# Thirteen products of ones with ones between the first conv units, and one key eviction moved ahead of a softplus

### Which function is being tuned?

```
hn = rms_norm(h, norm1[i])
proj = hn @ w_in[i]
u_conv, u_pool, q, k, v, gates = jnp.split(proj, splits, axis=-1)
y_a = conv_module(u_conv, ...)            # GLU, causal 31-tap depthwise conv, layer norm, silu, matmul
y_b = pool_mixer(u_pool, ...)
y_c = stick_breaking_attention(q, k, v) @ w_attn_out[i]
g = jax.nn.sigmoid(gates).reshape(b, l, N_BRANCH, D_MODEL)
h = h + (g[:, :, 0] * y_a + g[:, :, 1] * y_b + g[:, :, 2] * y_c) @ w_o[i]
h = h + gated_conv_mlp(rms_norm(h, norm2[i]), w_up[i], ffn_dw_w[i], ffn_dw_b[i], w_down[i])
```

### Which lines change?

Behind the first halves of units 0, 1 and 2 TensorE does 1, 1 and 6 further products of `ones` with `ones`, behind the second halves 1, 1 and 3, thirteen in all, into the statistics bank like the ten at the start. And the eviction of the last but one key unit in the list, (2, 2), stands behind its own unit instead of the next one; in that place it comes ahead of the step `scores`.

```diff
+FILL_HALF = (1, 1, 6)
+
+FILL_REST = (1, 1, 3)
@@ first_stage
-            late = HELD_EVAC_AFTER if key in s.HELD else units.index(key) + KEY_EVAC_LATER
+            late = HELD_EVAC_AFTER if key in s.HELD else units.index(key) + (KEY_EVAC_LATER if key != keys[-2] else 0)
             if min(late, len(units) - 1) == i:
                 after[name].append(("evac", key))
@@ TensorE's program
             e.wait_ge(consts_set, 1)
-            for _ in range(WARM_UPS):
-                e.matmul(psum[:, STAT_BANK, 0:P], ones[:, :], ones[:, :], start=True, stop=True)
+
+            def fill(n):
+
+                for _ in range(n):
+                    e.matmul(psum[:, STAT_BANK, 0:P], ones[:, :], ones[:, :], start=True, stop=True)
+
+            fill(WARM_UPS)
@@
             for u in range(HALVED):
                 own_unit(u, UNITS[u], slice(0, KC // 2))
+                fill(FILL_HALF[u])
             for step in STEPS:
@@
                     elif u < HALVED:
                         own_unit(u, name, slice(KC // 2, KC))
+                        if u < len(FILL_REST):
+                            fill(FILL_REST[u])
```

### What did one profiled run look like?

One profiled execution on the slowest core, in us unless ns is written; L12 is line 12 of the kernel. 1 busy time (PEld: TensorE's weight loads), 2 busy tenths in 40 slices (PEclk: granted clock), 3 DMA queues, 4 the chain that ended last, 5 costly groups with the idle time before them and its releaser, 6 DMA issues.

```text
span 346.8 us, 6120 instructions; the slowest of 8 cores (342.9 to 346.8 us)
## 1 busy us (share of the span) xinstructions
PE 336.9 (97%) x2472; PEld 317.9 (92%) x2472; DVE 173.6 (50%) x367; ACT 151.8 (44%) x279; POOL 100.5 (29%) x75
## 2 busy tenths in 40 slices
PE   7699999999999999999999999999999999999994
PEld 7699999999999988888886999999999999999992
DVE  1167578996881423444454581166665234323432
ACT  1146665111134724555654103376555545454534
POOL 3002550502262021000000131155666544554420
PEclk9699999999999999999999999999999999999999
DMA  6999999655418613344300499999999999990001
GB/s 158 308 326 312 334 326 326 198 180 178 129 17 292 237 60 123 127 151 160 110 2 0 132 298 318 335 347 346 285 320 346 328 350 334 308 361 27 2 0 60
DMA packets 20763, 74.13 MB, mean 214 GB/s; under 512 B 2304, under 2 KB 2560, under 8 KB 20352
## 3 DMA queue, kind: packets, MB, share of 16 engines
q1 hardware_dynamic: 20592, 73.50, 64.8%
q10 hardware_dynamic: 144, 0.26, 0.2%
HBM read 73.22 MB, written 0.52 MB: 213 GB/s over the span
## 4 chain that ended last, share of the span: by engine, by line
PE 94%; DMA 3%; ACT 1%; SPq 1%; DVE 0%; issue 0%; ACTq 0%
PE psum L1468 25%; PE psum L1253 18%; PE psum L1225 9%; PE psum L1227 8%; PE psum L1226 8%; PE psum L1444 4%; PE psum L1486 3%; PE psum L1492 3%; PE psum L1488 3%; DMA raw<-weights 3%; PE psum L1383 2%; PE psum L1298 2%; PE psum L1417 2%; PE psum L1369 1%; PE psum L1405 1%; PE psum L1346 1%
## 5 line engine op out<-in xcount | busy, mean ns | idle before, releaser
L1468 PEld LDWEIGHTS psum<-hn_normed,raw 128*128 128x128 f32 x672 | 78.3, 190 | 1.7
L1468 PE MATMUL psum<-hn_normed,raw 128*128 128x130 f32 x672 | 78.6, 274 | 0.0
L712 POOL TENSOR_TENSOR slab_lo<-raw,slab_hi 128x1024 fp32r<-128x1024 f32 x24 | 56.8, 2367 | 52.7 <-ACT slab_hi L869 52.7
L1253 PE MATMUL psum<-xg,raw 128*128 128x130 f32 (+2 forms) x384 | 50.3, 290 | 3.5 <-DMA raw<-weights 3.5
L1253 PEld LDWEIGHTS psum<-xg,raw 128*128 128x128 f32 x384 | 48.8, 199 | 4.3 <-DMA raw<-weights 4.2
L1189 DVE SCALAR_TENSOR_TENSOR acc<-psum,cols,acc 128x128 f32<-128x128 f32 x48 | 16.8, 351 | 47.5 <-ACT acc L900 47.5
L900 ACT ACTIVATE acc<-psum,cols 128x128 f32<-128x128 f32 x48 | 19.2, 450 | 23.3 <-PE psum L1468 23.3
L1225 PE MATMUL psum<-x_hi,wk_hi 128*128 128x256 f32 (+1 forms) x80 | 25.0, 313 | 0.0
L869 ACT ACTIVATE slab_hi<-raw 128x1024 fp32r<-128x1024 f32 x24 | 24.9, 1042 | 0.0
L1226 PE MATMUL psum<-x_lo,wk_hi 128*128 128x256 f32 (+1 forms) x80 | 24.3, 303 | 0.0
L1227 PE MATMUL psum<-x_hi,wk_lo 128*128 128x256 f32 (+1 forms) x80 | 24.3, 303 | 0.0
(11 more groups left out here) (198 smaller groups left out, 637.2 us busy)
## 6 DMA issues: line engine op xcount, KB each, us to landing
raw<-weights SPq DMA_DIRECT2D x115, 512.0 KB, 9.1
early_raw<-weights SPq DMA_DIRECT2D x12, 512.0 KB, 13.6
x_past<-x_past SPq DMA_DIRECT2D x2, 1024.0 KB, 15.0
raw<-weights SPq DMA_DIRECT2D x6, 256.0 KB, 8.3
x_past<-x_past SPq DMA_DIRECT2D x1, 1088.0 KB, 17.0
final_g<-final_norm SPq DMA_DIRECT2D x1, 512.0 KB, 7.3
x_past<-x_past SPq DMA_DIRECT2D x1, 384.0 KB, 11.0
own_block<-x_own SPq DMA_DIRECT2D x1, 324.0 KB, 3.5
```

What stands on the lines that cost most here:

```text
L712: e.tensor_tensor(slab_lo[j % SPLITS][:, :], raw_of(("down", j))[:, :, :].rearrange("p k n -> p (k n)"), slab_hi[j % SPLITS][:, :].bitcast ...
L1253: last = e.matmul(psum[:, unit_bank(u), 0:TC - t0], w[:, k, :], xg[:, k, t0:TC], start=k == 0, stop=k == KC - 1)
L1468: last = e.matmul(psum[:, UP_BANKS[j % 3] + which, 0:T], w[:, k, :], normed[:, k, :], start=k == 0, stop=k == KC - 1)
```

### How fast was the old version?

| | before |
|---|---|
| median of three runs | 349.58 us |
| profiled execution, its own time | 348.92 us |
| its span, slowest core (core 2) | 346.8 us |
| spans of the eight cores | 342.9 to 346.8 us |
| TensorE matmul busy | 336.9 us (97%) |
| weight load, VectorE, ScalarE, GpSimd busy | 317.9, 173.6, 151.8, 100.5 us |
| share of TensorE in the chain that ended last | 94% |
| share of DMA in that chain | 3% |
| DMA moved | 74.13 MB, mean 214 GB/s |

### Did it help?

The kernel needs nearly the same time, 0.23% less.

The changed kernel took 348.01 us in the median of 21 runs, the kernel before, run in turn with it, 348.95: ratio 0.9977, 95% interval 0.9966 to 0.9987. That is 0.9 us less, where 0.9 had been forecast on a median that was itself 0.6 us too high (349.58 of three runs, 348.95 of 21). Within the 0.5% that had been named as no change, but clear of the noise. The eviction delivered its part as worked out, and the products kept the clock as worked out, but what they brought did not come the way the sum said, as the experiments show.

The account below looks back on a forecast made before the run. The slowest core bounds the time, cores differing only ahead of the first value tile. Clock gain, products' cost and 0.42 for the eviction left cores 6 and 7 slowest at 345.9 us: 0.9 less, 348.7 from 349.58; range 347.4 to 350.2.

Parts of the forecast that it names:

- the sum: Core by core, clock gain, products' cost and eviction added up: slowest then core 6 or 7 at 345.9 us, 0.9 less.
- The eviction: Ahead of the first value tile: moving the (2, 2) eviction into VectorE's idle time gains 0.42 us on every core.
- The next thing late: Ahead of the first value tile: GpSimd's last low part of the value weights, ready at 123.31, 1.65 us early.
- Price and cover of the products: Gaps of units 0 to 2: 0.22 us a product; first eight hidden, five later ones 1.1 us, partly taken by waits.
- The fear for core 5: Core 5, second half unit to unit 3: twelve products, 2.6 us, in 1.49 of slack; up to 1.1 us late.
- The clock stays up: About 12 to 20 us: with the gaps filled, TensorE keeps its upper clock level; given 0.9.
- What the clock gives back: Core 2, ahead of the second pool unit: 3.0 us faster records, but start only 23.60 to 22.4, gain 1.2 us.
- The time around the span: Outside the slowest core's span: execution time less span, 2.1 us, carried unchanged into the forecast.
- The clock falling all the same: Rival, second halves on core 2: clock falls and five products cost 2.1 us there; time 351.3 us, chance 0.09.
- Cores of a pair in step: Rival, gate 21's weights: cores 4 and 5 pay 1.4 us as 6 and 7 do; 349.5 us, chance 0.22.
- the rival in which this wait does not come back: Gate 21's wait on cores 6 and 7 absent, core 0 sets the end at 345.5; 348.3 us, chance 0.23.
- the signs of being wrong: A core at 0.5 at 12 to 18 us; gate 21's wait growing or spreading; pool weights early on a low-clock core.

Follow-up runs that it names:

- the second batch: The change and a kernel with its thirteen products at TensorE's program end, timed beside the kernel before: 348.16 and 348.62 us against 348.89.
- the first timing: The whole change against the kernel before, 21 runs in turn: 348.01 us against 348.95, ratio 0.9977.
- its twin: Kernel before with the eviction moved and the thirteen products behind TensorE's last matmul instead of in the gaps: 348.62 us against 348.89, ratio 0.9989.
- the first kernel with the other order of loads: The whole change, with the second pool unit's weights loaded ahead of key 0's, steps unmoved: 372.30 us against 373.35 before, at the lower clock.

### Why was the prediction right, and which step of it failed?

*The eviction.* Right in place and mechanism, and in size within the errors. The wait of 0.35 us and the slow first step went on all cores; 0.42 was forecast, 0.60 +- 0.14 measured as mean span against before, 0.40 +- 0.10 for the whole change in the second batch. The next thing late would have been GpSimd's low part, and it was not.

*Price and cover of the products.* Right: 0.223 us each, hidden ahead of the second halves on core 4, and the five others taken up by the waits further on where there are such waits. The fear for core 5 (up to 1.1 us late) came true on core 4 of the profile of the products alone, 1.2 us, but not as a general loss; the mean span is that of before. One reading was off without harm: the sum took the warm-ups as records at the lower level, but the granted clock reads 1.00 there; only their pace, 0.45 us a product, is that of the lower level.

*The clock stays up.* Right, 0.9 had been given to it: no core in 160 spans of the first timing is under 0.9945.

*What the clock gives back.* This step failed. It took core 2's 23.60 and brought it down to 22.4, the landing read in that execution, which for that core is sound, and let the time fall by the 0.5 us that separate core 2 from the next slowest, as if the slowest core of every execution were one that had paid the clock. The same text had seen that cores 0 and 4 gain nothing, because their unit starts at the landing anyway, and that was the more frequent case, six cores of nine. Averaged over executions, the largest span with the products alone is 346.77 +- 0.20 against 346.70 +- 0.12, where 0.5 us less was expected. The term is mis-sized: 0.5 forecast, -0.1 +- 0.2 measured with the products alone and 0.1 +- 0.3 between the change and its twin. One execution's slowest core is a chance pick of the worst load times; on the slowest core of the three full-clock profiles with thirteen products in the gaps and the old order of loads and steps the landing was at 22.7 to 23.4, and no faster TensorE moves it.

*The time around the span.* The prediction carried it along as a constant, 2.1 us. It is not constant: 2.57 and 2.42 us on average before, 2.13 to 2.17 with thirteen more products. This 0.25 to 0.4 us, which no step of mine had, stands about where the 0.5 of the clock stood. That the total came out at 0.9 is to that extent luck.

*The rivals.* The clock falling all the same: did not happen. Cores of a pair in step: the wait at gate 21 is 0.4 us on core 6 and nowhere else in this profile, and core 4 was not caught. So the profile is that of the rival in which this wait does not come back, and not that of the forecast: cores 6 and 7 ended at 343.7 and 345.2 us where the sum had 345.9 for the slowest, and core 4 was the slowest at 345.7. The rival's 348.3 is nearer to the measured 348.01 than the forecast's 348.7, which is right in the difference (0.9) and not in the level. Of the signs of being wrong that the prediction named, the last came up in a later profile: weights landing well before 22 us, at 21.1, on a core that had lost its clock, where it cost 1.7 us.

### What carries over to other kernels?

A stretch at half clock behind a wait for data is worth only what the next landing allows (here 1.2 us of 3.0 on one core, next to nothing on six of nine): find the next wait of the same core first, and compare cores that kept their clock and still ended late. When low clock and long span go together across cores, ask what makes both; take away the one and look at the mean over all cores and executions, not at one profile's slowest. An added piece of dead work needs a twin that has it where it can do nothing, or its effect on the program itself passes for the effect it was meant to have. And an eviction behind an operation that waits for another engine can cost what it delays: here moving it into the idle time ahead was a gain without a price that showed.

### What did the runs show of the hardware that I had not expected?

The time outside the largest span is 2.06 to 2.24 us in 126 of 126 executions of kernels with 26 more matmul records, and over 2.5 us in 42 of 149, up to 3.33, in kernels with none or 16 more; the longer program loads 20 packets of instructions instead of 19.

The granted clock of core 2 before reads 1.00 from 0 to 5 us, yet the ten warm-up products take 0.45 us each there, twice the 0.223 of the same product at 11 us in the changed kernel. So a granted clock of 1.00 in the first microseconds is not to be taken for full speed.

The clock fell behind gaps of very unequal length: after one of 2.65 us in the kernel with the products at its end, and after one of 1.29 (with one of 1.37 ahead of it) on core 5 of the kernel with the eviction alone; core 1 of that profile had two like these, 1.26 and 1.31, and kept it.

On two chips almost every execution, of the kernel before too, had long stretches at a granted clock of 0.81: 373.35 us instead of 349. Core 4 of the first kernel with the other order of loads, window by window (columns as above, without the other engines):

```profile
0.00:20.00 20.00, 18.74 (x125) 1.00 0.89 270
20.00:40.00 20.00, 20.00 (x152) 0.82 0.98 338
40.00:60.00 20.00, 20.00 (x157) 0.86 0.99 320
...
100.00:120.00 20.00, 18.59 (x143) 1.00 0.65 204
...
240.00:300.00 60.00, 60.00 (x399) 0.82 0.90 271
```

On all eight cores of this profile it reads 1.00 from 120 to 200 us and under 1.00 in stretches ahead of and behind that.

The Trainium skill (TensorE: Matmul & The Clock Gate, Part 1) describes such a third level, 13/16 of the clock once three cores of a die run dense matmuls. The number agrees with 0.81; but on the chip of the first and second batch eight cores ran the same dense matmuls at 1.00 in most executions, so here it is a matter of the chip and the execution, not of the kernel.
